# Twelve of 31 convolution taps on VectorE, and the first modulation in two halves, in a two-layer hybrid backbone

### Which function is being tuned?

```python
shift1, scale1, gate1, shift2, scale2, gate2 = ...      # silu(c) @ w_mod + b_mod
h = rmsnorm(x, norm_mix) * (1 + scale1) + shift1
u = h @ w_in
xa, ya, xb, xc = split(u)
...                                                      # A: gated linear recurrence, B: Fourier mixing
v = xc[..., :512] * sigmoid(xc[..., 512:])               # C
v = dwconv(v, conv_c_w, conv_c_b, 15, 15)                # 31 taps, each channel by itself
out_c = silu(layernorm(v) * g + beta)
m = concat(rmsnorm(out_a), rmsnorm(out_b), rmsnorm(out_c))
x = x + gate1 * (m @ w_out)
...                                                      # SwiGLU feed-forward, residual
```

### What was edited?

In stage C, tiles 0 and 1 of each layer keep 19 taps on PE; taps 19 to 30 are made on DVE (`taps`), between the gates, into the float32 result, and `conv_out` for these two tiles moves from ACT to DVE and adds PE's part from PSUM. The gate is now ACT's sigmoid and not a tanh, so its factor of a half is gone. The first modulation's blocks come in another order (0 to 3, 8 to 11, then 4 to 7, 12 to 15), the second eight go to another PSUM bank, and modulation vector and hb are made in two halves of x's tiles.

```diff
+TAPS = [19, 19, 31, 31]
...
     if k == "start":
-        return [(0, at[1])]
+        return [(0, (0, 1, 2, 3, 8, 9, 10, 11, 4, 5, 6, 7, 12, 13, 14, 15)[at[1]])]
...
+def cols(b):
+
+    return TAPS[b[2]] * 128 if b[0] == "dgC" else COLS.get(b[0], BLK)
...
     # PE
-                        group(7, 2, [(bv[:, kt, tl * 128:(tl + 1) * 128], scv[:, kt * 2:kt * 2 + 2])
+                        bk = 0 if ml == 0 and b < 16 and b % 8 >= 4 else 7
+                        group(bk, 2, [(bv[:, kt, tl * 128:(tl + 1) * 128], scv[:, kt * 2:kt * 2 + 2])
...
-                    bk = take("four", ("cc", l, j, c), S["vc"].at(l, j, c))
+                    bk = take("four", ("cc", l, j, c), S["vcd" if j < 2 else "vc"].at(l, j, c))
                     group(bk, W, [(bv[:, t, :], vpads[j % 2][:, g0:g0 + ng, t:t + 256])
-                                  for t in range(31)]).then_inc(*S["cc"].inc(l, j, c))
+                                  for t in range(TAPS[j])]).then_inc(*S["cc"].inc(l, j, c))
...
     # ACT
-                act.activation(out=T1[:, t0:t0 + W], in_=ps[:, bank_of[("incv", l, j, c, 1)], 0:W], func=AF.Tanh,
-                               scale=0.5).then_inc(*S["tg"].inc(l, j, c))
+                act.activation(out=T1[:, t0:t0 + W], in_=ps[:, bank_of[("incv", l, j, c, 1)], 0:W],
+                               func=AF.Sigmoid, scale=1.0).then_inc(*S["tg"].inc(l, j, c))
...
-                act.wait_ge(*S["mA"].at(l, 7))
-                for c in range(3):
-                    conv_out(l, 0, c)
...
                 for c in range(3):
-                    conv_out(l, 1, c)
                     group_square(l, "A", 2 + c)
...
+            for h in range(2):
+                act.wait_ge(*S["amod"].at(0, 0, h, 1))
+                for c, (t0, W) in enumerate(CH):
+                    for kt in ((5, 6, 7), (11, 12, 13))[h]:
+                        ...
...
     # DVE
+            def first_mod(h):
+
+                pm = ps[:, 0 if h else 7, 0:192].rearrange("p (f j) -> p f j", f=96, j=2)
+                dve.wait_ge(*S["mod"].at(0, 31 if h else 23))
+                for i, f0 in enumerate((8 * h, 16 + 8 * h)):
+                    for j in range(2):
+                        dve.tensor_tensor(out=modv[:, 0, f0:f0 + 8, j], in0=pm[:, f0:f0 + 8, j],
+                                          in1=pv[:, PV_OFF[("bmod", 0)] + f0:PV_OFF[("bmod", 0)] + f0 + 8],
+                                          op=ALU.add).then_inc(*S["modv"].inc(0, 0, h, 2 * i + j))
+                dve.wait_ge(*S["modv"].at(0, 0, h, 3))
+                for j in range(2):
+                    dve.scalar_tensor_tensor(out=Amod[:, 0, 0, 8 * h:8 * h + 8, j],
+                                             ...
+                dve.wait_ge(*S["amod"].at(0, 0, h, 1))
...
+            def taps(l, j, t0, t1):
+
+                v = vcs[j].rearrange("p (a b) -> p a b", a=NSEG, b=SEG)
+                dve.wait_ge(*S["vph"].at(l, j, 1))
+                for t in range(t0, t1):
+                    w = pvc("cct", l, (t - TAPS[j]) * 2 + j)
+                    if t == TAPS[j]:
+                        dve.tensor_scalar(out=v, in0=vpads[j][:, :, t:t + 256], scalar1=w, scalar2=pvc("ccb", l, j),
+                                          op0=ALU.mult, op1=ALU.add).then_inc(*S["tap"].inc(l, j, t))
+                    else:
+                        dve.wait_ge(*S["tap"].at(l, j, t - 1))
+                        dve.scalar_tensor_tensor(out=v, in0=vpads[j][:, :, t:t + 256], scalar=w, in1=v, op0=ALU.mult,
+                                                 op1=ALU.add).then_inc(*S["tap"].inc(l, j, t))
+
+            def conv_out(l, j):
+                dve.wait_ge(*S["tap"].at(l, j, 30))
+                for c, (t0, W) in enumerate(CH):
+                    dve.wait_ge(*S["cc"].at(l, j, c))
+                    dve.tensor_tensor(out=vcs[j][:, t0:t0 + W], in0=vcs[j][:, t0:t0 + W],
+                                      in1=ps[:, bank_of[("cc", l, j, c)], 0:W], op=ALU.add).then_inc(*S["vcd"].inc(l, j, c))
...
-                glu(l, 0)
-                glu(l, 1)
+                for c in range(3):
+                    glu(l, 0, c)
+                taps(l, 0, 19, 27)
+                glu(l, 1, 0)
+                glu(l, 1, 1)
+                taps(l, 0, 27, 31)
+                glu(l, 1, 2)
                 if l == 0:
                     mod_final(0, 2)
-                glu(l, 2)
+                conv_out(l, 0)
+                taps(l, 1, 19, 24)
+                glu(l, 2, 0)
+                taps(l, 1, 24, 28)
+                glu(l, 2, 1)
+                taps(l, 1, 28, 31)
+                glu(l, 2, 2)
                 recip(("B", l), None)
                 for c in range(3):
                     group_prep(("B", l), c)
+                conv_out(l, 1)
                 for i in range(4):
                     scale_group(l, "B", i)
-                glu(l, 3)
+                for c in range(3):
+                    glu(l, 3, c)
...
-            mod_final(0, 0)
-            dve.wait_ge(*S["amod"].at(0, 0, 1))
-            dve.wait_ge(*S["nmt"].at(0, 0, 2, 9))
-            for c, (t0, W) in enumerate(CH):
-                for kt in range(10):
-                    ...
+            for h in range(2):
+                first_mod(h)
+                for c, (t0, W) in enumerate(CH):
+                    for i, kt in enumerate(((0, 1, 2, 3, 4), (8, 9, 10, 14, 15))[h]):
+                        dve.tensor_scalar(out=hb[:, kt, t0:t0 + W], in0=x[:, kt, t0:t0 + W],
+                                          ...
```

More of the change, by code:

```diff
@@ L30 @@
 PV_LAYER = [("nm", 16), ("nf", 16), ("caw", 32), ("cab", 8), ("ba", 16), ("bx", 16), ("lam", 16),
-            ("ccb", 4), ("lng", 4), ("lnb", 4), ("on", 16), ("bmod", 96)]
+            ("ccb", 4), ("lng", 4), ("lnb", 4), ("on", 16), ("bmod", 96), ("cct", 24)]
 PV_OFF = {}
@@ L42 @@
 HEAD = 1
-COLS = {"out1": 3072, "inB": 2048, "dgC": 31 * 128}
+TAPS = [19, 19, 31, 31]
+COLS = {"out1": 3072, "inB": 2048}
 def mods_after(l, at):
@@ L179 @@
     "inb", "xbt", "y", "ycp", "p1", "mB",
-    "incv", "tg", "glu", "vph", "cc", "vc", "vcb", "vs", "lnm", "lnq", "lnv", "ln", "mC",
+    "incv", "tg", "glu", "vph", "tap", "cc", "vc", "vcd", "vcb", "vs", "lnm", "lnq", "lnv", "ln", "mC",
     "msc", "op", "tp", "xup",
@@ L229, in build_once @@
         lrup = sb("lrup", [128, L, 3, 16], F32)
-        cvt = sb("cvt", [128, 32], F32)
-        cvth = sb("cvth", [128, 32], F32)
         scv = sb("scv", [128, 32], BF16)
@@ L247, in build_once @@
         block = es.enter_context(nc.Block())
+        cvt, cvth = rstd[:, 1200:1232], rstd[:, 1232:1264]
         def f32(reg, off, *shape):
@@ L305, in wblk @@
         def wblk(b, k):
-            s, n = slot_of[b], COLS.get(b[0], BLK)
+            s, n = slot_of[b], cols(b)
             ap = wr[:, s, 0:n] if s < 3 else b16(mr, 6144 + 2048 * (s - 3), BLK)[:, 0:n]
@@ L344, in _ @@
         def _(sp):
-            sp.dma_start(out=cvt[:], in_=dr["cv"]).then_inc(*S["cv"].inc(by=16))
+            sp.dma_start(out=cvt, in_=dr["cv"]).then_inc(*S["cv"].inc(by=16))
             sp.dma_start(out=pv[:], in_=dr["pv"]).then_inc(*S["pv"].inc(by=16))
@@ L441, in mods @@
                     if (ml, b) == (0, 16):
-                        pe.wait_ge(*S["modv"].at(0, 0, 1))
+                        pe.wait_ge(*S["modv"].at(0, 0, 0, 3))
                     if (ml, b) == (0, 32):
@@ L520, in xa @@
                 if n == 0:
-                    pe.wait_ge(*S["hb"].at(l, 0, c, 15))
+                    pe.wait_ge(*(S["hb"].at(0, 1, c, 13, "x") if l == 0 else S["hb"].at(l, 0, c, 15)))
                     if l == 0:
-                        pe.wait_ge(*S["hbv"].at(c, 9))
+                        pe.wait_ge(*S["hbv"].at(1, c, 4))
                 bk = take("main", ("xa", l, n, c), S["xpad"].at(l, n, c))
@@ L636, in conv_c @@
                 b = ("dgC", l, j)
-                bv = wblk(b, 31)
+                bv = wblk(b, TAPS[j])
                 pe.wait_ge(*landed(b))
@@ L758, in _ @@
                 norm_spread(("nm", 0), c)
+            owner[0] = S["modv"].at(0, 0, 1, 3)
             for i in range(8, 16):
@@ L866, in stage_ab @@
                 act.wait_ge(*S["lrupd"].at(l, 4))
-                act.wait_ge(*S["hb"].at(l, 0, 2, 15))
+                act.wait_ge(*(S["hb"].at(l, 0, 2, 15) if l else S["hb"].at(0, 1, 2, 13, "x")))
                 if l:
@@ L920, in conv_out @@
                 act.activation(out=vcs[j][:, t0:t0 + W], in_=ps[:, bank_of[("cc", l, j, c)], 0:W], func=AF.Identity,
-                               scale=0.5, bias=pvc("ccb", l, j)).then_inc(*S["vc"].inc(l, j, c))
+                               scale=1.0, bias=pvc("ccb", l, j)).then_inc(*S["vc"].inc(l, j, c))
             def group_square(l, g, i):
@@ L980, in ln_parts @@
                 t0, W = CH[c]
-                act.wait_ge(*S["vc"].at(l, j, c))
+                act.wait_ge(*S["vcd" if j < 2 else "vc"].at(l, j, c))
                 if j or c:
@@ L1035, in _ @@
```

(57 more changed lines are left out.)

### Where does the old version spend its time?

One profiled execution on the slowest core, in us unless ns is written; L12 is line 12 of the kernel. 1 busy time (PEld: TensorE's weight loads), 2 busy tenths in 40 slices (PEclk: granted clock), 3 DMA queues, 4 the chain that ended last, 5 costly groups with the idle time before them and its releaser, 6 DMA issues.

```text
span 3760.1 us, 56656 instructions; the slowest of 8 cores (3742.6 to 3760.1 us)
## 1 busy us (share of the span) xinstructions
PE 3484.5 (93%) x22898; PEld 1946.5 (52%) x22898; DVE 1350.1 (36%) x1942; ACT 881.3 (23%) x1383; POOL 166.1 (4%) x318
## 2 busy tenths in 40 slices
PE   1489899989999999999987999998999999999996
PEld 1255555545555555555553555554555555555553
DVE  1567615632213031221345772365131313121226
ACT  2277432330000000000047862235000000000003
POOL 0000000000000000000000000000000000000000
PEclk9999999999999999999998999999999999999998
DMA  9757845476665666566461344334333333333323
GB/s 210 134 96 135 165 103 108 82 129 118 109 116 101 118 110 115 107 114 117 82 179 32 61 80 109 80 69 85 62 58 66 57 68 57 63 61 58 66 45 114
DMA packets 67070, 361.04 MB, mean 96 GB/s; under 512 B 7808, under 2 KB 14336, under 8 KB 33024
## 3 DMA queue, kind: packets, MB, share of 16 engines
q0 software_dynamic: 45216, 304.21, 45.1%
q1 hardware_dynamic: 21600, 53.21, 4.4%
HBM read 640.51 MB, written 21.05 MB: 176 GB/s over the span
## 4 chain that ended last, share of the span: by engine, by line
PE 88%; DVE 4%; DMA 3%; ACT 2%; issue 2%; another core or an unknown queue 1%; SPq 0%; DVEq 0%; ACTq 0%; POOL 0%; POOLq 0%
PE ps L429 86%; DMA sb_x<-xT 1%; DMA sb_wr<-ws 1%; PE ps L477 1%; ACT sb_hb L809 1%; DMA sb_wr<-pstr 1%; DVE sb_x L1362 1%; PE ps L459 1%; DVE sb_x L1136 0%; DVE sb_x L1162 0%; DVE sb_m L1147 0%; ACT sb_x L862 0%; DVE sb_x L1182 0%; DVE sb_rstd L1147 0%
## 5 line engine op out<-in xcount | busy, mean ns | idle before, releaser
L429 PE MATMUL ps<-sb_hb,sb_wr 128*128 128x512 bf16 (+1 forms) x7776 | 1437.1, 346 | 33.7 <-DVE sb_rstd L1147 9.6
L429 PEld LDWEIGHTS ps<-sb_hb,sb_wr 128*128 128x128 bf16 x7776 | 761.5, 98 | 683.2 <-issue 51.1
L429 PE MATMUL ps<-sb_m,sb_wr 128*128 128x512 bf16 (+1 forms) x4584 | 855.7, 344 | 0.8 <-DMA sb_wr<-ws 0.7
L1162 DVE SCALAR_TENSOR_TENSOR sb_x<-ps,sb_modv,sb_x 128x512 f32<-128x512 f32 (+1 forms) x768 | 505.3, 661 | 514.1 <-PE ps L429 492.3
L1376 DVE TENSOR_TENSOR sb_m<-sb_m,ps 128x512 bf16<-128x512 f32 (+1 forms) x264 | 158.0, 599 | 1375.3 <-PE ps L429 1368.9
L429 PE MATMUL ps<-sb_hb,sb_m 128*128 128x512 bf16 (+1 forms) x3360 | 613.7, 345 | 19.1 <-ACT sb_hb L809 19.1
L1032 ACT ACTIVATE sb_m<-ps 128x512 f32<-128x512 f32 (+1 forms) x264 | 138.9, 527 | 2089.5 <-PE ps L429 2088.5
L429 PEld LDWEIGHTS ps<-sb_m,sb_wr 128*128 128x128 bf16 x4584 | 436.2, 98 | 368.1 <-issue 17.9
L429 PEld LDWEIGHTS ps<-sb_hb,sb_m 128*128 128x128 bf16 x3360 | 328.0, 98 | 300.0 <-issue 25.7
L429 PE MATMUL ps<-sb_m 128*128 128x512 bf16 (+1 forms) x1920 | 355.2, 343 | 0.0
L429 PEld LDWEIGHTS ps<-sb_m 128*128 128x128 bf16 x1920 | 182.5, 98 | 149.4 <-issue 2.3
(11 more groups left out here) (112 smaller groups left out, 1427.7 us busy)
## 6 DMA issues: line engine op xcount, KB each, us to landing
sb_wr<-ws POOLq DMA_DIRECT2D x173, 1024.0 KB, 9.8
sb_m<-ws POOLq DMA_DIRECT2D x83, 1024.0 KB, 9.6
sb_x<-xT SPq DMA_DIRECT2D x32, 640.0 KB, 22.2
sb_wr<-ws POOLq DMA_DIRECT2D x16, 768.0 KB, 6.9
sb_x<-xs SPq DMA_DIRECT2D x16, 640.0 KB, 12.1
sb_wr<-pstr POOLq DMA_DIRECT2D x8, 1024.0 KB, 8.9
xs<-sb_x SPq DMA_DIRECT2D x32, 256.0 KB, 7.1
yT<-sb_x SPq DMA_DIRECT2D x32, 256.0 KB, 2.5
```

What stands on the lines that cost most here:

```text
L429: ins = pe.matmul(out, lt, rh, start=(i == 0), stop=(i == len(pairs) - 1))
L1162: dve.scalar_tensor_tensor(out=x[:, ft, t0:t0 + W], in0=ps[:, bank, 0:W], scalar=modc(l, gate, ft, CJ[c]), in1=x[:, ft, t0:t0 + W], op0=AL ...
```

### How long did it take before?

| | |
|---|---|
| time, median of 3 runs | 3757.66 us (3754.65 to 3757.97) |
| the profiled execution: its own time | 3761.67 us |
| the profiled execution: span of the slowest core | 3760.1 us (cores 3742.6 to 3760.1) |
| PE busy | 3484.5 us, 93% |
| DVE busy | 1350.1 us, 36% |
| ACT busy | 881.3 us, 23% |
| chain that ended last | PE 88%, DVE 4%, DMA 3%, ACT 2% |

### Faster or slower?

About level: a run takes 0.41% less time than it did.

| | before | changed |
|---|---|---|
| time, median of all runs | 3757.97 us | 3743.96 us |
| time, median of undisturbed runs | 3756.5 us (4) | 3740.4 us (4) |
| ratio, 95% interval | | 0.9959 [0.9942, 0.9976] |
| profiled execution: slowest core's span | 3760.1 us | 3742.4 us |
| profiled execution: mean span of the 8 cores | 3751.9 us | 3733.2 us |

The account below looks back on a forecast made before the run. TensorE was taken to bound the kernel, busy 93% of the span. Its terms, 26.4 - 1.8 - 4.0 - 1.6 = 19.0 us less, gave 3738.5 us, range 3729 to 3749.

Parts of the forecast that it names:

- 26.4 us off TensorE: Stage C convolution: 36 matmuls, 6.6 us, leave each of two tiles in two layers, 26.4 us less on TensorE.
- Stages behind it kept the gain: After stage C in both layers: what follows is bound by TensorE and should keep the gain.
- A pass of 1.55 us for a tap: DVE in stage C: each chained 128x1280 tap pass takes 1.55 us, about 1.6 us with the wait between.
- the feared pass of 3.1 us: DVE taps: bf16 at odd offsets costs 3.1 us, gates 12 us later per tile, near 3780 us; slower by over 0.2%: 0.04.
- Stands of 0.9 us in each layer and 4.0 us more in the first: Stage C: TensorE waits about 0.9 us per layer for a late gate; layer 1's modulation block comes 4.0 us later.
- The start 1.6 us later: First modulation: DVE, busy with the reciprocal root multiply and hb's first half, makes TensorE start 1.6 us later.

Follow-up runs that it names:

- the taps alone: The changed kernel with the first modulation put back as before, taps on VectorE kept: 0.9938, 3739.4 us; again beside the whole change: 0.9936, 3742.2 us.
- The halves alone: The kernel before with only the first modulation in halves, all 31 taps on TensorE, gate still a tanh: ratio 0.9993, 3762.7 us against 3762.5.

### Why was the prediction right, and where it was off?

The kernel became faster because TensorE, which sets the end of nearly every stage, has 144 matmuls less to do: 36 in each of four convolution tiles, 17.01 us down to 10.49 for a tile where the clock is full. With eleven of the twelve taps on VectorE left out those tiles' stages gave 26.6 us; the whole change gave 15.4 us in the first comparison (ratio 0.9959 [0.9942, 0.9976]) and 17.0 in a second (0.9943 [0.9924, 0.9963]). The difference was given back in three places where VectorE came late: stage C of each layer, where TensorE waited and then ran at a lower clock, and the start.

- **26.4 us off TensorE.** Right: 26.6 measured with VectorE's passes left out, against 144 matmuls of 0.183 us. About half a microsecond of the 26.6 is clock and not matmuls: the first convolution tile of layer 1 took 18.1 us in the mean of the cores before, where 17.01 is its time at the full clock, and 11.0 in that run, where 10.48 is. Stages behind it kept the gain, as said.
- **A pass of 1.55 us for a tap.** Right: 1.552 us in the mean of 44, bf16 input at odd offsets or not; the feared pass of 3.1 us, which would have made the time 3780 us, did not come about. The first tap and the seven chained to it take 13.1 us, 1.64 us apart, where 1.6 was said. The Trainium skill (VectorE: DVE Perf Modes, section "The TRN2 errata — SBUF-src ops pay a fixed extra latency per instruction") gives an fp32 `tensor_tensor` add of N elements (N + 151) / 0.96 ns, by which 1,280 elements are an estimate of 1.49 us. The fp32 adds of that shape in this trace take 1.49 us and agree; the taps, read in five windows of 256, take 0.06 us more.
- **Stands of 0.9 us in each layer and 4.0 us more in the first.** The places were right, but this is the term that was mis-sized: 5.8 us were counted and 8.7 measured. In layer 1 the first modulation block came 3.9 us later: TensorE stood 1.75 us before the last chunk of the second tile, and 4.35 us and not 2.20 before the block. That is the 4.0 us said for the block; the 0.9 us before it are part of them and were counted twice. What was put at nothing is the clock: only idle time was counted, and the matmuls behind a stand also ran slower. Behind 4.35 us without work TensorE's granted clock was 0.79 in the mean of a stretch of 14 us, part of it at 1.2 and part at 2.4 GHz; a tile of 57 matmuls took 12.4 to 13.3 us and not 10.5, and the convolution stretch gave 11.7 us and not 13.2. Layer 2 lost 3.3 us where 0.9 were counted: the gate came later than counted, so that TensorE stood 1.75 us there too; about 1.1 us went at an earlier stand (the last section), and 0.4 behind the first convolution. With the same taps in an order that lets the gates go first, and the modulation sums ahead of them, the clock was 1.00 there, the tile took 10.48 us, both stands were gone, and the time was 27.3 us below the kernel before (0.9927 [0.9911, 0.9944]).
- **The start 1.6 us later.** Right in sign and mechanism: with the halves the first matmul comes 34.9 to 35.9 us after the multiply by the reciprocal root begins, on every core of every kernel that has them, since VectorE's own work fills that time; the last block's landing no longer counts. That is 2.3 us more behind the last block's sums in the mean (8.3 for 6.0), 1.7 where the change and the taps alone were run side by side, 4 us and more on cores whose last block lands early, nothing where it lands late. The halves alone left the time where it was (0.9993 [0.9961, 1.0025]); the taps alone were 3.5 us faster than both together in the same runs, which their intervals do not separate.

So 19.0 us was forecast, 26.4 less 7.4, and 15.4 came, 26.4 less 11.0: 2.9 of the missing us are the stands and the slower clock behind them, 0.7 the start. Within the 2.9, the microsecond counted twice in layer 1 hid part of what the clock took. The time, 3744.0 us, lies in the range of 3729 to 3749.

### What carries over to other kernels?

When work moves from the engine that sets the end to one with gaps, count where in its program order the new work stands. Here stage C, from its first matmul to its last modulation block in layer 1 and to the output projection in layer 2, took 306.0 us before, in the mean of the cores and summed over both layers, and 288.3 us with 24 passes in each layer, of which eight in a row stood in front of a gate that TensorE waited for. With 22 of the 24 left out they took 278.8 us, so the passes cost 9.5 us; with all 24 between and behind the gates, and the modulation sums moved ahead of them, 277.1. By the times the two orders differ by about 10 us too (17.0 us gained, against 27.3), but their intervals overlap. Price a stand of TensorE with what the clock takes after it, not by its idle time alone, and as a range: stands of one length were followed by different losses. Splitting a step so that half of it can begin early gains only if the engine that makes it is idle then; a constant distance on all cores from that engine's earlier work to the end of the step tells that it is not.

### What was not expected of the hardware?

The length of a stand of TensorE did not decide what followed. In the changed kernel the 32 matmuls of 256 columns behind the stand of 1.75 us ran at full speed on every core (3.65 us), and the 57 behind that of 4.35 us on none. But in the kernel before, behind 2.20 us, layer 1's first convolution tile took 17.0 us on three cores and 18.3 to 19.9 on five. Cores 5 and 3 show both:

```profile
467.90 0.94 PE L429 MATMUL ps<-sb_scv,sb_wr 128*128 128x2 bf16 x32 [2.19 <-DVE sb_modv L1107]
468.70 17.01 PE L429 MATMUL ps<-sb_m,sb_wr 128*128 128x512 bf16 x93
```

```profile
475.35 0.99 PE L429 MATMUL ps<-sb_scv,sb_wr 128*128 128x2 bf16 x32 [2.20 <-DVE sb_modv L1107]
476.20 19.92 PE L429 MATMUL ps<-sb_m,sb_wr 128*128 128x512 bf16 x93
```

In layer 2, before the second tile's in_c, 4.26 us of idle time was followed by 96 matmuls in 19.9 to 20.1 us on seven cores of the change (first profile) and in 19.13 on the eighth, as long as they take behind 3.91 us on every core of the kernel with the taps alone. In the kernel with the other order a stand of 4.42 us even cost less than one of 4.26, as cores 3 and 5 show:

```profile
2243.25 22.36 PE L437 MATMUL ps<-sb_hb,sb_wr 128*128 128x256 bf16 x128 [4.42 <-DVE sb_m L1278]
```

```profile
2248.30 23.64 PE L437 MATMUL ps<-sb_hb,sb_wr 128*128 128x256 bf16 x128 [4.26 <-DVE sb_m L1278]
```

What does decide it was not tried, and stays open.

The 0.35 us between 3.91 and 4.26 came from VectorE, which in the change, on all eight cores, stood 0.46 us ahead of one and the same scan, with nothing in the profile to release it (core 0):

```profile
2253.62 0.17 DVE L1225 TENSOR_TENSOR sb_x<-sb_x,sb_maskt 128x4 f32<-128x4 f32 x1
2254.24 2.88 DVE L1228 TENSOR_TENSOR_SCAN sb_x<-sb_x,sb_h0t 128x1280 f32<-128x1280 f32 x1 [0.46 <-DVE sb_x L1225]
```

In the kernels with the halves alone and with the taps alone the same scan begins 0.1 us after the instruction before it. In the kernel before, a pause of 0.46 us stands ahead of another instruction, a copy some 25 us earlier, again on all eight cores, and TensorE's stand stays at 3.91 us; in the kernel with the other order it stands one instruction ahead of that scan. Where it stands differs between these kernels and is the same on all cores of one. Its cause was not tried, and stays open.
